# Moving a kernel's weight halves, and all that is allocated behind them, by 64 bytes

## The chip, the cores and the metric

The kernel runs on one core of a Trainium2 chip. The metric is the device time of one execution in microseconds. Two executions of the kernel before took 3491.16 and 3494.61 us, median 3492.89 us.

## The reference, cut to what matters

Two stacks of layers run on one sequence of 512 tokens with 1024 channels, all in fp32. The first stack has two layers, each with two SwiGLU feed-forward blocks, a hybrid mixer and a gate. The second has four mixers (a state-space one, two attentions, a gated one). Nearly all the arithmetic is products of an activation with a weight matrix:

```python
def swiglu(x, w_in, w_out):
    a, b = jnp.split(x @ w_in, 2, axis=-1)          # 1024 -> 2 x 2816
    return (jax.nn.silu(a) * b) @ w_out             # 2816 -> 1024
...
def hybrid_mixer(u, w_in, ...):
    z = u @ w_in
    ...
    return merged @ w_out
...
h = h + FFN_RES * swiglu(rmsnorm(h, g_ff1[i]), w_ff1_in[i], w_ff1_out[i])
h = h + hybrid_mixer(rmsnorm(h, g_mix[i]), w_in[i], ...)
```

## The kernel before, in words

Activations lie transposed: 128 channels on the partitions, one chunk per 128 channels, 512 tokens along the partition (a chunk is 2048 bytes of each partition). A product `x @ w` is computed in three terms, so that TensorE can take fp32 numbers in its faster one-pass form (fp32r): the weight is split into a high and a low half, the activation too, and the sum is high x high, high x low and low x high.

The class `Gemm` (L189) does all these products. Its unit is a block of up to 8 weight tiles of 128 x 128 (`UNIT_K`). For each unit:

- SyncE loads the weights into one of four slots of `RAW` (L251). It waits for `low_ready` first.
- ScalarE copies the slot into `WH`, rounded to fp32r: the high half (L287). It waits for the load and for `unit_done`, which TensorE gives when it has finished the unit that used this slot of `WH` and `WL` before. There are two slots of each.
- GpSimd subtracts: `WL = RAW - WH`, the low half (L265).
- TensorE does two matmuls for each of the unit's chunks with `WH` (L327 against the activation's high half, L328 against its low half), and then one for each chunk with `WL` (L336). Each loads a 128 x 128 weight tile (512 bytes of each partition) and streams 512 columns of the activation (2048 bytes) against it. 24 matmuls make a full unit.

```python
for c in range(k):
    ...
    e.matmul(out, m.WH[:, s, c, 0:t.cols], H[:, k0 + c, :], ...)     # L327
    e.matmul(out, m.WH[:, s, c, 0:t.cols], L[:, k0 + c, :], ...)     # L328
...
for c in range(k):
    mm = e.matmul(out, m.WL[:, s, c, 0:t.cols], H[:, k0 + c, :], ...) # L336
```

The activation's two halves `H` and `L` are one of several pairs. Products that read the residual stream use `UH` and `UL`. The second product of a feed-forward block uses `HH` and `HL`. Some others use `MH`/`ML`, `M2H`/`M2L`, `U2H`/`U2L`, `ZH`/`QL` and `PH`/`PL`. VectorE and ScalarE take the results out of PSUM and write the next activation; attention, norms and the state-space part (L1064, L1088, L1098 and others) are woven between the units. The order of the work on each engine is the order of a list of steps, written out; semaphores join the engines.

Buffers are allocated one behind the other in the order of the calls to `sb`. The pairs other than `UH`/`UL` lie in regions that are used again and again by later phases; all of these regions start behind the small constants that follow `WL`.

Of the kernel before, what the change touches and what calls it, by code (L numbers as in the profile page):

```python
# [16 lines left out]
P = 128  # L17
# [39 lines left out]
class Signal:  # L57


    def __init__(self, handle):  # L60
        self.sem = handle
        self.total = 0
# [56 lines left out]
class Machine:  # L119


    def __init__(self, nc, ctx):
        self.nc, self.ctx = nc, ctx
        sem = lambda n: Signal(ctx.enter_context(nc.semaphore(n)))
        self.raw_ready = [ctx.enter_context(nc.semaphore(f"raw_ready{i}")) for i in range(RAW_SLOTS)]
        self.high_ready = sem("high_ready")
        self.low_ready = sem("low_ready")
        self.unit_done = sem("unit_done")
        self.acc_free = [ctx.enter_context(nc.semaphore(f"acc_free{i}")) for i in range(2)]
        self.act_out = sem("act_out")  # L130
        self.splits = sem("splits")
        self.squares = sem("squares")
        self.stat = sem("stat")
        self.root = sem("root")
        self.vec = Order(ctx.enter_context(nc.semaphore("vec_order")))
        self.sca = Order(ctx.enter_context(nc.semaphore("sca_order")))
        self.units = 0
        self.tiles = 0
        self.act_tiles = self.act_out.reserve(2) + 2
        self.unit_k = []  # L140
        self.raw_total = [0] * RAW_SLOTS
        self.raw_value = []

        sb = self.sb
        self.X = sb("X", [P, DC, SEQ])
        self.UH = sb("UH", [P, DC, SEQ], F32R)
        self.UL = sb("UL", [P, DC, SEQ], F32R)
        self.RAW = sb("RAW", [P, RAW_SLOTS, UNIT_K, P])
        self.WH = sb("WH", [P, SPLIT_SLOTS, UNIT_K, P], F32R)
        self.WL = sb("WL", [P, SPLIT_SLOTS, UNIT_K, P], F32R)  # L150
        self.R = sb("R", [P, SEQ])
        self.TURN = sb("TURN", [P, 2, SEQ])
        self.ROOT, self.SQ = self.TURN[:, 0, :], self.TURN[:, 1, :]
        self.SS = sb("SS", [P, SEQ])
        self.PRE = sb("PRE", [P, 2, SEQ])
        self.FUN = sb("FUN", [P, 2, SEQ])
        self.T = sb("T", [P, SEQ])
        self.T2 = sb("T2", [P, SEQ])
        self.ONES = sb("ONES", [P, P])
        self.IDENT = sb("IDENT", [P, P])  # L160
        self.EPSC = sb("EPSC", [P, 1])
        self.ZERO = sb("ZERO", [P, 1])
        self.ps = ctx.enter_context(nc.psum_tensor("ps", [P, 8, SEQ], F32))
        self.WORK = self.ps[:, 7, :]


    def sb(self, name, shape, dt=F32, ctx=None):
        return (ctx or self.ctx).enter_context(self.nc.sbuf_tensor(name, shape, dt))
# [3285 lines left out]
```

## Time and profile before

| | |
|---|---|
| executions without profile | 3491.16 and 3494.61 us, median 3492.89 us |
| profiled execution, its own time: span from first to last instruction (no other time is told for it) | 3488.0 us |
| mean granted TensorE clock | 0.980 of full speed |
| TensorE matmul busy | 3342.4 us, 96% of the span, 16266 matmuls |
| weight loads busy | 2624.5 us, 75% |
| VectorE, ScalarE, GpSimd busy | 1846.4 us (53%), 1130.7 us (32%), 1384.8 us (40%) |
| DMA | 335.02 MB, mean 96 GB/s |

Read it so: a matmul's busy time is modelled and overlaps the next one's, so what a matmul costs is the distance from its start to the start of the next, not its duration. That distance is read from the view in order of time, or as a count of matmuls in a stretch in which TensorE is busy throughout.

### The profile page before, as it was taken

How to read it: one execution, taken by the hardware profiler on the slowest of the kernel's cores; microseconds unless marked ns; L12 is line 12 of the kernel's file. 1: busy time of each engine (PE TensorE's matmuls, PEld its weight loads, DVE VectorE, ACT ScalarE, POOL GpSimd, SP SyncE). 2: the span in 40 equal slices, each digit the busy share in tenths (PEclk: the TensorE clock that was granted, in tenths of full speed). 3: DMA queues.
4: the chain of work that ended last, by engine and by line, in shares of the span. 5: the costliest groups of instructions: out<-in, count | busy, mean ns of one | idle time of the engine just before them, and what ended most of it. 6: DMA issues, size and time to landing. Idle time of an engine off the chain costs nothing.

```text
span 3488.0 us, 43947 instructions
## 1 busy us (share of the span) xinstructions
PE 3342.4 (96%) x16266; PEld 2624.5 (75%) x16266; DVE 1846.4 (53%) x2926; ACT 1130.7 (32%) x1846; POOL 1384.8 (40%) x693
## 2 busy tenths in 40 slices
PE   9999999899999999999999999998999979998998
PEld 7888777678887688887767788876776656776676
DVE  5633378676433464334877643236445638574753
ACT  4222234422222322223443222223325643343332
POOL 4444464344444344445544444442242223322341
PEclk9999999999999999999999999999999989999999
DMA  5333332134423344233313442344641212321221
GB/s 144 97 111 92 97 91 61 58 116 140 130 86 104 100 128 135 88 100 89 78 43 95 127 131 88 95 147 139 198 121 55 61 49 64 64 46 58 87 84 47
DMA packets 632188, 335.02 MB, mean 96 GB/s; under 512 B 97773, under 2 KB 621678, under 8 KB 630478
## 3 DMA queue, kind: packets, MB, share of 16 engines
q1 hardware_dynamic: 607006, 285.75, 29.4%
q10 hardware_dynamic: 23680, 44.32, 3.4%
q0 software_dynamic: 1328, 2.62, 0.2%
q8 instruction: 110, 1.80, 0.2%
q14 instruction: 64, 0.52, 0.0%
HBM read 308.65 MB, written 23.98 MB: 95 GB/s over the span
## 4 chain that ended last, share of the span: by engine, by line
PE 84%; DVE 8%; issue 3%; ACT 3%; POOL 1%; ACTq 0%; DVEq 0%; POOLq 0%
PE ps L336 25%; PE ps L327 25%; PE ps L328 25%; PE ps L1098 1%; PE ps L1064 1%; PE ps L1088 1%; POOL WL L265 1%; PE ps L497 1%; DVE UL L816 1%; DVE T L825 1%; POOL YP L1825 0%; PE ps L3239 0%; DVE X L830 0%; DVE SS L429 0%; PE ps L2725 0%
## 5 line engine op out<-in xcount | busy, mean ns | idle before, releaser
L265 POOL TENSOR_TENSOR WL<-RAW,WH 128x1024 fp32r<-128x1024 f32 (+4 forms) x606 | 1294.4, 2137 | 2056.2 <-ACT WH L287 2056.0
L327 PE MATMUL ps<-UH,WH 128*128 128x512 f32 x3056 | 1227.8, 402 | 57.9 <-DVE UL L816 24.1
L328 PE MATMUL ps<-UL,WH 128*128 128x512 f32 x3056 | 1199.8, 393 | 0.0
L287 ACT ACTIVATE WH<-RAW 128x1024 fp32r<-128x1024 f32 (+4 forms) x605 | 570.9, 945 | 1224.5 <-PE ps L336 1174.8
L336 PE MATMUL ps<-UH,WL 128*128 128x512 f32 x3056 | 768.0, 393 | 4.5 <-POOL WL L265 4.5
L327 PEld LDWEIGHTS ps<-UH,WH 128*128 128x128 f32 x3056 | 577.3, 189 | 218.6 <-issue 38.4
L336 PEld LDWEIGHTS ps<-UH,WL 128*128 128x128 f32 x3056 | 571.2, 188 | 134.1 <-issue 8.4
L328 PEld LDWEIGHTS ps<-UL,WH 128*128 128x128 f32 x3056 | 577.9, 189 | 125.2 <-issue 7.4
L327 PE MATMUL ps<-HH,WH 128*128 128x512 f32 x704 | 279.2, 397 | 0.0
L328 PE MATMUL ps<-HL,WH 128*128 128x512 f32 x704 | 276.9, 393 | 0.0
L365 DVE TENSOR_TENSOR PRE<-ps,R 128x512 f32<-128x512 f32 x144 | 99.4, 691 | 291.0 <-PE ps L336 286.8
L1695 DVE TENSOR_TENSOR ps<-ps,R 128x512 f32<-128x512 f32 x88 | 61.6, 700 | 326.9 <-PE ps L336 326.1
L435 DVE SCALAR_TENSOR_TENSOR X<-ps,X 128x512 f32 x48 | 33.2, 691 | 338.9 <-PE ps L336 338.9
L1704 ACT ACTIVATE FUN<-PRE 128x512 f32<-128x512 f32 x88 | 55.6, 632 | 423.9 <-DVE PRE L365 423.9
L336 PE MATMUL ps<-HH,WL 128*128 128x512 f32 x704 | 185.0, 395 | 0.0
L327 PEld LDWEIGHTS ps<-HH,WH 128*128 128x128 f32 x704 | 132.1, 188 | 33.3
L336 PEld LDWEIGHTS ps<-HH,WL 128*128 128x128 f32 x704 | 132.2, 188 | 32.1
L328 PEld LDWEIGHTS ps<-HL,WH 128*128 128x128 f32 x704 | 132.2, 188 | 30.9
L1792 DVE SCALAR_TENSOR_TENSOR ps<-CA,PV,ps 128x512 f32<-128x512 f32 x168 | 127.0, 756 | 6.1
L1155 ACT ACTIVATE S<-ps,NM 128x128 f32<-128x128 f32 (+3 forms) x128 | 66.3, 524 | 86.3 <-DVE NM L1112 81.7
L1088 PE MATMUL ps<-IDENT,S 128*128 128x128 f32 x432 | 70.7, 294 | 24.6 <-ACT PT L1170 12.3
L1088 PEld LDWEIGHTS ps<-IDENT,S 128*128 128x128 f32 x432 | 49.7, 149 | 36.6 <-issue 15.8
(434 smaller groups left out, 3528.6 us busy)
## 6 DMA issues: line engine op xcount, KB each, us to landing
RAW<-w_ff_in SPq DMA_DIRECT2D x176, 512.0 KB, 3.8
RAW<-w_in SPq DMA_DIRECT2D x72, 512.0 KB, 3.9
RAW<-w_ff_out SPq DMA_DIRECT2D x64, 384.0 KB, 3.4
RAW<-w_ff_out SPq DMA_DIRECT2D x64, 320.0 KB, 3.1
RAW<-d_w_in SPq DMA_DIRECT2D x24, 512.0 KB, 3.8
CM<-cm_dram ACTq DMA_DIRECT2D x8, 1088.0 KB, 8.8
RAW<-b_w_in SPq DMA_DIRECT2D x17, 512.0 KB, 3.7
RAW<-w_out SPq DMA_DIRECT2D x16, 512.0 KB, 3.8
```

The source lines that it names most:

```text
L265: e.tensor_tensor(m.WL[:, s, 0:k, :], m.RAW[:, r, 0:k, :], m.WH[:, s, 0:k, :].bitcast(F32), ALU.subtract).then_inc(m.low_ready.sem, 1)
L287: e.activation(m.WH[:, s, 0:k, :], m.RAW[:, r, 0:k, :], ACT.Copy).then_inc(m.high_ready.sem, 1)
L327: e.matmul(out, m.WH[:, s, c, 0:t.cols], H[:, k0 + c, :], start=(x == 0 and c == 0), stop=False)
L328: e.matmul(out, m.WH[:, s, c, 0:t.cols], L[:, k0 + c, :], start=False, stop=False)
L336: mm = e.matmul(out, m.WL[:, s, c, 0:t.cols], H[:, k0 + c, :], start=False, stop=last)
L365: ins = t.pre(e, i, pre, ps) if t.pre else e.tensor_tensor(pre, ps, m.R[0:t.cols, :], ALU.mult)
L497: mm = e.matmul(m.ps[:, 7, :], m.ONES[:], self.renorm.squared(c), start=(c == 0), stop=(c == DC - 1))
L1088: mm = e.transpose(m.ps[:, 4 + a % 2, j * P:(j + 1) * P], self.buf.S[:, a % 4, j * P:(j + 1) * P], m.IDENT[:])
L1155: e.activation(B.S[:, c, 0:kk], m.ps[:, 2 + x % 2, 0:kk], ACT.Exp, bias=B.NM[:, c:c + 1], accum_out=B.RS[:, c:c + 1]).then_inc(m.exped.sem, 1)
L1695: e.tensor_tensor(m.WORK, ps, m.R[:], ALU.mult).then_inc(*g.frees())
L1704: act=None if half else (lambda e, i, pre, fun: e.activation(fun, pre, ACT.Silu))))
L1792: e.scalar_tensor_tensor(dst, src, wj, y, ALU.mult, ALU.add).then_inc(*v.next())
```

## The change

One tensor of 64 bytes per partition is allocated between `RAW` and `WH`. Nothing reads or writes it. No instruction is added, removed or moved; the addresses in those that touch `WH`, `WL` or anything behind them are 64 higher.

```diff
         self.UL = sb("UL", [P, DC, SEQ], F32R)
         self.RAW = sb("RAW", [P, RAW_SLOTS, UNIT_K, P])
+        sb("GAP_HALVES", [P, 16])
         self.WH = sb("WH", [P, SPLIT_SLOTS, UNIT_K, P], F32R)
         self.WL = sb("WL", [P, SPLIT_SLOTS, UNIT_K, P], F32R)
         self.R = sb("R", [P, SEQ])
```

Where buffers start in each partition, in bytes (the places follow from the order of allocation and the sizes):

| buffer | before | before, modulo 512 | after, modulo 512 |
|---|---|---|---|
| `X`, `UH`, `UL`, `RAW` | 16512, 32896, 49280, 65664 | 128 | 128 |
| `WH`, `WL` | 82048, 90240 | 128 | 192 |
| `R`, `TURN`, `SS`, `PRE`, `FUN`, `T`, `ONES`, `IDENT` | 98432 and on | 128 | 192 |
| start of the regions: `HH`, `XIN`, `G`, `UF`, `QB`, `QL`, `ZC`, `VF` | 122880 | 0 | 64 |
| `HL`, `MH`, `ML`, `M2H`, `M2L`, `U2H`, `U2L`, `ZH`, `PH`, `PL` | 167936, 163840, 180224 and others | 0 | 64 |
| `VM`, `VB` (regions of the second stack's attentions) | 204800, 161792 | 0 | 64 |
| `V`, `S`, `PT` of the first stack's attention | 205280, 213472, 221664 | 480 | 32 |

Every chunk is 2048 bytes and every weight tile 512 bytes, so these remainders hold for each chunk and each tile of a buffer.

## Rows read from the trace of the kernel before

**Rows 1.** The page: busy us and share, then granted clock in 40 slices.

```profile
PE 3342.4 (96%) x16266; PEld 2624.5 (75%) x16266; DVE 1846.4 (53%) x2926; ACT 1130.7 (32%) x1846; POOL 1384.8 (40%) x693
...
PEclk9999999999999999999999999999999989999999
```

**Rows 2.** The page: chain that ended last, shares by engine and line.

```profile
PE 84%; DVE 8%; issue 3%; ACT 3%; POOL 1%; ACTq 0%; DVEq 0%; POOLq 0%
PE ps L336 25%; PE ps L327 25%; PE ps L328 25%; PE ps L1098 1%; PE ps L1064 1%; PE ps L1088 1%; POOL WL L265 1%; PE ps L497 1%; DVE UL L816 1%; DVE T L825 1%; POOL YP L1825 0%; PE ps L3239 0%; DVE X L830 0%; DVE SS L429 0%; PE ps L2725 0%
```

**Rows 3.** Waits: engine, line, waited for: total us, times, longest.

```profile
POOL WL L265 <- ACT WH L287: 2056.0, 580, 38.3
ACT WH L287 <- PE ps L336: 1174.8, 386, 8.5
```

**Rows 4.** Stretches, TensorE alone: us, busy (matmuls), clock, DMA; `UH`, `HH` three times, `MH`, `M2H`.

```profile
156.00:256.00 100.00, 100.00 (x443) 1.00 0.37 113
266.00:366.00 100.00, 100.00 (x430) 1.00 0.31 94
1002.00:1102.00 100.00, 100.00 (x430) 1.00 0.32 93
1446.00:1546.00 100.00, 100.00 (x430) 1.00 0.32 94
710.00:747.00 37.00, 37.00 (x161) 1.00 0.29 85
2579.00:2606.00 27.00, 27.00 (x118) 1.00 0.38 98
```

**Rows 5.** L327 and L328 by tiles: matmul durations ns, minimum/median/maximum.

```profile
L328 PE MATMUL ps<-UL,WH x3056: 387/389/628, 10.5 to 3472.8; 128*128 128x512 f32 x190, 128*8 128x512 f32 x1
L327 PE MATMUL ps<-HH,WH x704: 392/398/398, 264.1 to 2297.4; 128*128 128x512 f32 x176
L328 PE MATMUL ps<-ML,WH x128: 390/393/404, 701.6 to 1926.5; 128*128 128x512 f32 x128
```

**Rows 6.** Order of time (start us, us, ...): `UH` products with weight tiles of 8 columns.

```profile
455.17 0.39 PE L327 MATMUL ps<-UH,WH 128*8 128x512 f32 x1
...
457.44 0.39 PE L327 MATMUL ps<-UH,WH 128*8 128x512 f32 x1
```

**Rows 7.** Order of time: `UH` products with weight tiles of 64 columns.

```profile
2937.07 0.39 PE L328 MATMUL ps<-UL,WH 128*64 128x512 f32 x1
...
2939.37 0.39 PE L328 MATMUL ps<-UL,WH 128*64 128x512 f32 x1
```

**Rows 8.** Order of time: `UH` products just after other work on TensorE.

```profile
3345.01 0.48 PE L327 MATMUL ps<-UH,WH 128*128 128x512 f32 x1
3345.32 0.40 PE L328 MATMUL ps<-UL,WH 128*128 128x512 f32 x1
...
3346.72 0.39 PE L328 MATMUL ps<-UL,WH 128*128 128x512 f32 x1
```

**Rows 9.** What ended idle time before L327, matmuls and weight loads: us, times.

```profile
  issue: 54.7, 96
  DVE UL L816: 48.1, 41
```

**Rows 10.** L1098 by tiles: matmul durations ns, first-stack attention and second-stack attention.

```profile
L1098 PE MATMUL ps<-PT,V x320: 272/273/476, 534.8 to 1827.6; 128*64 128x128 f32 x160
L1098 PE MATMUL ps<-TURN,VM x320: 272/273/476, 3025.9 to 3187.9; 128*64 128x128 f32 x160
```

**Rows 11.** Order of time, GpSimd: a low half's subtraction and its idle time before.

```profile
206.91 2.40 POOL L265 TENSOR_TENSOR WL<-RAW,WH 128x1024 fp32r<-128x1024 f32 x1 [4.40 <-ACT WH L287]
```

**Rows 12.** L1825, GpSimd by tiles: durations ns, minimum/median/maximum.

```profile
L1825 POOL TENSOR_TENSOR YP<-YP,FUN x32: 1266/1294/1472, 448.0 to 1817.0; 128x512 f32<-128x512 f32 x32
```

**Rows 13.** Groups by shape: line, tiles, count; busy us, mean ns; idle before.

```profile
L265 POOL TENSOR_TENSOR WL<-RAW,WH 128x512 fp32r<-128x512 f32 x32 | 42.6, 1334 | 78.6 <-ACT WH L287 78.6
```

**Rows 14.** DMA issues of the outputs: count, KB each, us to landing.

```profile
out<-ZD SPq DMA_DIRECT2D x8, 256.0 KB, 2.0
```

## The prediction

> **What bounds the kernel now.** I read the page first: TensorE is busy 96% of the span, at full clock in nearly all slices [rows 1], and the chain that ended last is TensorE for 84%, three quarters of it the three lines of the weight products [rows 2]. The waits say that the makers of the weight halves are early: GpSimd waits 2056 us for ScalarE's high half, ScalarE 1174.8 us for TensorE to give a slot back [rows 3]. So the time is a number of matmuls times the distance between their starts, and a change that only moves addresses matters if that distance depends on addresses.
>
> It seems to. In a stretch in which TensorE never idles, nearly two matmuls run at any moment, so I take 2 off each count. With `UH`/`UL` streaming, 441 matmuls take 100 us, 226.8 ns each. With `HH`/`HL` it is 428, 233.6 ns, in three stretches of different layers alike. `MH` has 159 in 37 us, 232.7 ns, and `M2H` 116 in 27 us, 232.8 ns. Each has the same shape, weights and full clock [rows 4]. The durations agree: 389 ns in the median for `UL`, but 392 to 398 for `HH`, and up to 404 for `ML` [rows 5]. The DMA's share is about the same, and these stretches lie beside different work of other engines. What divides the slow from the fast is the start of the streamed buffer: modulo 512 bytes, `UH` and `UL` start where `WH` and `WL` start, at 128; all the others start at 0, 128 bytes away from the weights.
>
> Three more readings bear on the cause. With weight tiles of 8 columns, so almost no weights read, `UH` steps by (457.44 - 455.17) / 10 = 227 ns [rows 6]: about 226.7 is the pace with nothing in the way. With tiles of 64 columns it steps by 230.0 ns [rows 7]. And after other work on TensorE the `UH` products run six steps at 1.40 / 6 = 233 ns [rows 8] before they are back at 227. So I read it as two reads of one engine, the streamed activation and the next weight tile, getting in each other's way, at a cost of some 6 ns a matmul; `UH` against `WH` falls into a pattern that avoids it, and buffers 128 bytes off never do.
>
> **The change, part by part.** *The `UH`/`UL` products.* `WH` and `WL` go to 192 modulo 512 and `UH`, `UL` stay at 128: the offset goes from 0 to 64 bytes. The trace has no product at 64. Below, the bound is 0: at the unobstructed pace there is nothing to gain. Nearest above are the rows at offset 128: +5.9, +6.0 and +6.8 ns. Between the ends I take +6.2, since what settles at offset 0 is the exception among the rows, and every other offset, and `UH` itself before it settles, is at 230 to 234. L327, L328 and L336 have 3056 such matmuls each, 9168. Some already run slowly after an interruption: the two commonest causes break the run 96 and 41 times [rows 9], others fewer; with nine or ten steps each I take 1500 off. 7670 x 6.2 ns = 48 us of TensorE time. How much of it is on the path: the chain holds 75% of 3488 = 2616 us of these lines, and all their matmuls (12528 with the other pairs, at about 228 ns) make 2860 us, so 0.91. That is **+43 us**.
>
> *The other pairs' products*, 3360 matmuls: both operands move by 64 bytes, the offset stays 128. Forecast 0. Bounds: if the place itself counts, they could fall to 226.8 (-6.2 x 3360 x 0.91 = -19 us) or rise by as much.
>
> *Attention and small products.* The same instruction reads `V` and `PT` at 480 modulo 512 in the first stack and `VM` and `TURN` at 0 and 128 in the second; minimum and median are 272 and 273 ns in both [rows 10]. Forecast 0.
>
> *GpSimd's subtraction* reads `RAW` and `WH`, until now at one offset. It takes 2.40 us and has 4.40 us idle ahead of it [rows 11]. GpSimd at other offsets (`YP` at 0, `FUN` at 128) takes 1294 ns for 512 columns, the subtraction 1334 [rows 12, 13]. Cost 0; it would need to take 2 us more before TensorE waited. ScalarE's copy is in the same position, with TensorE as what it waits for [rows 3].
>
> *DMA.* `RAW`, which takes most bytes, stays. The last transfers, `out` from `ZD`, land in 2.0 us [rows 14]; even a tenth more or less on the last of them would be 0.2 us, and I take 0.
>
> *If the products slow down*, what is late next is nothing: each unit gives the loaders and splitters 0.15 us more.
>
> The sum, against the profiled execution: 3488 + 43 = 3531 us. The median of the runs is 4.9 us above that span, so I forecast 3492.9 + 43 = **3536 us**, +1.2%.
>
> **A rule against this.** The rows show one matmul stream paced at 226.8 or 232.7 to 233.6 ns with all else alike [rows 4]. The Trainium skill, page "SBUF — State Buffer", section "Who interferes with whom", says that PE has two independent SBUF read ports, one for the moving operand and one for the weights, and that "PE and ACT never wait on anyone". By that rule no offset matters, the change costs 0 and the time is 3493 us. The durations of 389 against 398 ns speak against it, unless something other than the offset divides the two groups.
>
> **The rivals.**
> - *No change, 3493 us.* Either the offset must reach some size before it disturbs, or what counts is where the streamed buffer itself starts (128 good, 0 bad), and `UH` doesn't move. For it: `UH` finds its fast pattern after every interruption, so it is robust; and the trace has only two offsets. Against it: the pace of 64-column tiles, 230 ns from the same `UH`, which says that the weights' reading takes part. This case holds the page's rule too.
> - *Slower by over 2%.* Two obstructions per matmul in place of one: 2 x 6.2 x 9168 x 0.91 = +103 us, 3596 us. Its place is the `UH` products; it decides from 70 us / (9168 x 0.91) = 8.4 ns a matmul. For it: `ML` has single durations of 404, 14 ns over its fastest [rows 5]. Against it: no stretch averages above 233.6.
> - *Faster.* The place counts rather than the offset, and the other pairs settle as `UH` does now: -19 us, 3474 us. For it: nothing but that their present place is bad. A gain of 2% would need 70 us, more than the slow pairs have to give.
> - *The change doesn't do what it says.* If the allocator rounded the gap up or away, the offset would be another; 64 is a multiple of the 32 bytes by which small buffers are placed, so I give it nothing of its own.
>
> **How the numbers follow.** The forecast case has 0.60, no change 0.24, two obstructions 0.11, faster 0.05. The forecast case's own range is from 3.2 ns (64-column tiles) x 7670 x 0.91 = +22 us to 6.8 x 9168 x 0.91 = +57 us: 3515 to 3550 us. The range for 8 in 10 takes in no change as well, with a few us on either side: 3482 to 3558 us. It leaves out two obstructions and most of faster. About 2% is what a measurement of this kernel surely tells from no change: over 2% faster 0.01; within 2% all of no change, nearly all of faster and 0.56 of the forecast case, 0.84; over 2% slower 0.11 and the forecast case's tail, 0.15.
>
> **What would show it.** In the changed kernel's profile, the stretch from 156 us should hold 430 matmuls in 100 us, not 443, and `UL` durations should have medians of 392 to 398 ns. `HH` stretches should keep 430. TensorE stays at 96%, GpSimd's wait for ScalarE grows by about as much as the span. If the `UH` stretch holds 443, the offset of 64 is harmless and the forecast is wrong at its first step; if `HH` stretches change, the place counts and not the offset; if `UH` falls under 425, it is two obstructions.

## The result, and the profile after

The changed kernel takes **3533.5 us** in the median of two executions (3529.7 and 3537.4), against 3492.9 before: a ratio of 1.0114, 95% interval 1.0097 to 1.0131. The profiled execution has a span of 3535.6 us, 47.6 more than before, at the same mean granted clock, 0.98.

The page of the changed kernel, busy us and shares, then the granted clock in 40 slices:

```profile
PE 3394.1 (96%) x16266; PEld 2627.8 (74%) x16266; DVE 1851.3 (52%) x2926; ACT 1130.4 (32%) x1846; POOL 1383.1 (39%) x693
...
PEclk9999999899999999999999999999999989999998
```

TensorE's matmul time rose by 51.7 us with the same 16266 matmuls; nothing else moved by more than 5 us, and TensorE still has 96% [rows 1]. The page's chain that ended last:

```profile
PE 85%; DVE 8%; issue 3%; ACT 2%; POOL 1%; ACTq 0%; DVEq 0%; POOLq 0%
PE ps L337 26%; PE ps L328 26%; PE ps L329 25%; PE ps L1099 1%; PE ps L1065 1%; PE ps L1089 1%; POOL WL L266 1%; PE ps L498 1%; DVE UL L817 1%; DVE T L826 1%; POOL YP L1826 0%; DVE X L831 0%; PE ps L3240 0%; PE ps L1213 0%; DVE SS L430 0%
```

Every line is one later than before, because of the added line: L327, L328, L336 are now L328, L329, L337. The chain runs over the same three [rows 2]. The waits of the changed kernel:

```profile
POOL WL L266 <- ACT WH L288: 2104.5, 581, 38.3
ACT WH L288 <- PE ps L337: 1211.5, 387, 9.9
```

GpSimd's wait for ScalarE grew by 48.5 us, nearly the growth of the span, and ScalarE's for TensorE by 36.7 [rows 3]: the makers of the weight halves are as early as ever. Stretches of the changed kernel, TensorE alone (us, busy with the count of matmuls, clock, DMA share, GB/s):

```profile
156.00:256.00 100.00, 100.00 (x435) 1.00 0.36 110
180.00:250.00 70.00, 70.00 (x301) 1.00 0.38 118
276.00:376.00 100.00, 100.00 (x432) 1.00 0.31 94
1002.00:1102.00 100.00, 100.00 (x432) 1.00 0.30 90
1446.00:1546.00 100.00, 100.00 (x432) 1.00 0.29 87
```

The first stretch had 443 before [rows 4]. Its 435 hide part of the fall, since eight small transposes have slid into it:

```profile
159.58 1.04 PE L2502 MATMUL ps<-IDENT,CRAW 128*128 128x128 f32 x8
```

The second stretch has `UH` products alone: 301, where the kernel before had 311 in the same 70 us. The three `HH` stretches hold 432, against 430 [rows 4]; the first of them is 10 us later than there, where the kernel before has 430 too. Durations in the changed kernel (ns, minimum/median/maximum):

```profile
L329 PE MATMUL ps<-UL,WH x3056: 388/394/632, 9.9 to 3520.2; 128*128 128x512 f32 x190, 128*8 128x512 f32 x1
L328 PE MATMUL ps<-HH,WH x704: 389/393/405, 272.5 to 2333.8; 128*128 128x512 f32 x176
```

`UL` went from a median of 389 to 394 [rows 5]. And in order of time, eight `UH` and `UL` matmuls:

```profile
195.92 0.40 PE L328 MATMUL ps<-UH,WH 128*128 128x512 f32 x1
...
197.32 0.40 PE L328 MATMUL ps<-UH,WH 128*128 128x512 f32 x1
197.55 0.39 PE L329 MATMUL ps<-UL,WH 128*128 128x512 f32 x1
```

From 195.92 to 197.32 are six steps of 1.40 / 6 = 233 ns: the pace that the kernel before had only after an interruption [rows 8] is now the settled one.

### The profile page after: what moved, and what is told of

Read it like the earlier page. It is cut to its first block, busy times and chain, and to the rows that moved or that the text cites. A ratio compares the mean times of both kernels' runs of the same rounds, so it can differ in the third digit from the quotient of the medians.

```text
span 3535.6 us, 43947 instructions
## 1 busy us (share of the span) xinstructions
PE 3394.1 (96%) x16266; PEld 2627.8 (74%) x16266; DVE 1851.3 (52%) x2926; ACT 1130.4 (32%) x1846; POOL 1383.1 (39%) x693
## 4 chain that ended last, share of the span: by engine, by line
PE 85%; DVE 8%; issue 3%; ACT 2%; POOL 1%; ACTq 0%; DVEq 0%; POOLq 0%
PE ps L337 26%; PE ps L328 26%; PE ps L329 25%; PE ps L1099 1%; PE ps L1065 1%; PE ps L1089 1%; POOL WL L266 1%; PE ps L498 1%; DVE UL L817 1%; DVE T L826 1%; POOL YP L1826 0%; DVE X L831 0%; PE ps L3240 0%; PE ps L1213 0%; DVE SS L430 0%
## 5 line engine op out<-in xcount | busy, mean ns | idle before, releaser
L328 PE MATMUL ps<-UH,WH 128*128 128x512 f32 x3056 | 1244.4, 407 | 57.7 <-DVE UL L817 26.3
L329 PE MATMUL ps<-UL,WH 128*128 128x512 f32 x3056 | 1217.1, 398 | 0.0
L337 PE MATMUL ps<-UH,WL 128*128 128x512 f32 x3056 | 785.8, 398 | 4.3 <-POOL WL L266 4.3
L328 PEld LDWEIGHTS ps<-UH,WH 128*128 128x128 f32 x3056 | 578.4, 189 | 235.7 <-issue 39.2
L337 PEld LDWEIGHTS ps<-UH,WL 128*128 128x128 f32 x3056 | 571.6, 188 | 151.2 <-issue 8.5
L329 PEld LDWEIGHTS ps<-UL,WH 128*128 128x128 f32 x3056 | 579.5, 190 | 139.9 <-issue 6.3
L329 PE MATMUL ps<-HL,WH 128*128 128x512 f32 x704 | 278.1, 395 | 0.0
L328 PE MATMUL ps<-HH,WH 128*128 128x512 f32 x704 | 277.6, 394 | 0.0
L337 PE MATMUL ps<-HH,WL 128*128 128x512 f32 x704 | 184.6, 395 | 0.0
L329 PEld LDWEIGHTS ps<-HL,WH 128*128 128x128 f32 x704 | 132.6, 188 | 31.4
L337 PEld LDWEIGHTS ps<-HH,WL 128*128 128x128 f32 x704 | 132.6, 188 | 31.2
L328 PEld LDWEIGHTS ps<-HH,WH 128*128 128x128 f32 x704 | 132.5, 188 | 31.0
```

Source lines behind the costliest of these rows:

```text
L328: e.matmul(out, m.WH[:, s, c, 0:t.cols], H[:, k0 + c, :], start=(x == 0 and c == 0), stop=False)
L329: e.matmul(out, m.WH[:, s, c, 0:t.cols], L[:, k0 + c, :], start=False, stop=False)
```

## The experiments

All are the kernel before with an unused tensor allocated at some place, two with one more edit as well, and keep its line numbers unless said otherwise. I call **distance** how many bytes the start of the weight tile lies above the start of the streamed chunk, modulo 256. In the kernel before it is 0 for `UH`/`UL` and 128 for `HH`/`HL` and the other pairs; in the changed kernel it is 64 and 128. The kernel before was timed anew with each series of experiments, with medians of 3490.9, 3491.2 and 3492.8 us, and the ratios are to those. The steps are worked out from each trace's exact starts: the mean distance from one full 128x128 by 512 matmul to the next of the same pair, where it is under 300 ns, some 8600 for `UH`/`UL` and 2108 for `HH`/`HL`. The span is that of the profiled execution.

| kernel | distance, `UH`/`UL` | step ns | `HH`/`HL` step ns | median us | ratio to before (95%) | span us |
|---|---|---|---|---|---|---|
| before | 0 | 227.3 | 233.3 | 3492.9 | | 3488.0 |
| changed | 64 | 233.3 | 232.6 | 3533.5 | 1.0114 (1.0097 to 1.0131) | 3535.6 |
| all_64 | 0 | 227.3 | 233.3 | 3491.9 | 1.0006 (0.9996 to 1.0015) | 3489.0 |
| halves_256 | 256 = 0 | 227.3 | 233.3 | 3495.3 | 1.0009 (0.9998 to 1.0019) | 3492.6 |
| regions_128 | 0 | 227.3 | **226.7** at distance 0 | 3472.1 | 0.9945 (0.9929 to 0.9962) | 3472.1 |
| wl_64 | `WH` 0, `WL` 64 | 228.8, 233.7 | 232.8 | 3509.2 | 1.0053 (1.0036 to 1.0070) | 3510.4 |
| ul_64 | `UH` 64, `UL` 0 | see below | 233.3 | 3509.2 | 1.0053 (1.0037 to 1.0070) | 3507.6 |
| halves_32 | 32 | 233.3 | 232.9 | 3537.8 | 1.0139 (1.0122 to 1.0156) | 3535.1 |
| halves_96 | 96 | 234.2 | 232.9 | 3538.2 | 1.0130 (1.0111 to 1.0149) | 3539.5 |
| halves_128 | 128 | 232.6 | 232.6 | 3523.3 | 1.0098 (1.0081 to 1.0115) | 3519.8 |
| halves_448 | 448 = 192 | 229.2 | 232.4 | 3503.7 | 1.0033 (1.0019 to 1.0046) | 3502.3 |
| halves_224 | 224 | 233.3 | 233.3 | 3540.5 | 1.0142 (1.0125 to 1.0159) | 3536.8 |

**Does the place count, or the distance?** all_64 moves every buffer, `X` to the last, and keeps all distances.

```diff
-        self.X = sb("X", [P, DC, SEQ])
+        sb("GAP_X", [P, 16]); self.X = sb("X", [P, DC, SEQ])
```

> The same 64-byte tensor ahead of X, so that every buffer of the kernel moves by 64 bytes and every distance between a streamed buffer and the weights stays. Theory (the distance between the streamed activation and the weight tile sets the pace, modulo 512 bytes): the UH/UL products keep 226.7 ns a matmul, the time is that of the kernel before, 3493 us within 5. Rival (the place itself counts, each buffer modulo 128 or 256): UH now starts at 192 and the products slow down as in the changed kernel, about 3530 us.

Measured: 3491.9 us, no change. The same two windows of all_64 as in the kernel before:

```profile
156.00:256.00 100.00, 100.00 (x447) 1.00 0.36 112
266.00:366.00 100.00, 100.00 (x430) 1.00 0.32 95
```

The first holds 447 where the kernel before has 443, since eight small transposes (L2501) fall into it here; its step is 227.3 ns in both. `HH` keeps its 430 though it starts 64 bytes further on, and `UH` keeps its fast pace though it moved too. The place is out, for all that the kernel reads and writes.

**Do the slow pairs become fast when they are brought to distance 0?** regions_128 leaves `UH`, `WH` and `WL` where they are and puts 128 bytes ahead of the regions.

```diff
-        m.RS, m.RI = B.RS, B.RI
+        sb("GAP_REG", [P, 32]); m.RS, m.RI = B.RS, B.RI
```

> The kernel before with 128 bytes ahead of the regions that hold HH, HL, MH, ML and the other pairs, so that they too start where WH and WL start, modulo 512. WH, WL, UH and UL don't move. Theory of the distance: the 3360 matmuls of the other pairs go from 233 to 226.7 ns, -6.2 x 3360 x 0.91 = -19 us, 3474 us, faster than both kernels; the HH stretches hold 443 matmuls in 100 us in place of 430. Rival (two-read interference only by chance of a phase, or the use of the buffers makes HH slow): 3493 us.

Measured: 3472.1 us, faster than both kernels: 18.7 us under the 3490.9 of the kernel before in the same series. A window inside the `HH` products, in the kernel before and then in regions_128, and the `HH` durations of regions_128:

```profile
276.00:376.00 100.00, 100.00 (x430) 1.00 0.32 95
```

```profile
276.00:376.00 100.00, 100.00 (x443) 1.00 0.34 99
```

```profile
L327 PE MATMUL ps<-HH,WH x704: 389/389/389, 265.7 to 2287.3; 128*128 128x512 f32 x176
```

443 in place of 430, and all durations at 389 where they reached from 392 to 398 [rows 5]. Work, order, shape and DMA are those of before, so the 6.6 ns that these matmuls lost were owed to the distance.

**Only one of the two weight halves.** wl_64 puts the 64 bytes between `WH` and `WL`.

```diff
-        self.WL = sb("WL", [P, SPLIT_SLOTS, UNIT_K, P], F32R)
+        sb("GAP_WL", [P, 16]); self.WL = sb("WL", [P, SPLIT_SLOTS, UNIT_K, P], F32R)
```

> The 64 bytes between WH and WL: only the low half of the weights (and what lies behind) moves, WH stays where UH is modulo 512. Theory of the distance: L327 and L328 with UH and UL keep 226.7 ns, L336 goes to about 233, a third of the effect of the change: +14 us, about 3507 us. If a single displaced operand spoils the settled pattern for the whole unit (it takes some ten matmuls to settle, and a unit has 16 with WH and 8 with WL): nearly the whole effect, 3525 to 3535 us. Rival (the effect comes from WH alone, through ScalarE's writes or GpSimd's reads of it): 3493 us.

Measured: 3509.2 us. The durations of wl_64, `UH` against `WH` and the same `UH` against `WL`:

```profile
L327 PE MATMUL ps<-UH,WH x3056: 387/389/1415, 9.9 to 3494.8; 128*128 128x512 f32 x190, 128*8 128x512 f32 x1
```

```profile
L336 PE MATMUL ps<-UH,WL x3056: 388/398/801, 26.9 to 3496.9; 128*128 128x512 f32 x190, 128*8 128x512 f32 x1
```

One activation at one address is fast against one weight buffer and slow against the other. It takes both operands to make the slow pace. After each `WL` block the `WH` steps need some ten matmuls to settle: by their place in the block, the first seven are at 229.5 to 234.7 ns in the mean, those from the twelfth on at 226.7 or 226.8. That is why they are at 228.8 in the mean and not at 227.3.

**How does it go on with the distance?** Five kernels change only the size of the tensor ahead of `WH`; all else keeps its distance of 128. The edit for the first:

```diff
-        self.WH = sb("WH", [P, SPLIT_SLOTS, UNIT_K, P], F32R)
+        sb("GAP_WH", [P, 64]); self.WH = sb("WH", [P, SPLIT_SLOTS, UNIT_K, P], F32R)
```

> A gap of 256 bytes in place of 64 ahead of WH: distance 256 between UH and the weights. Theory of the distance modulo 512: slow, 3525 to 3540 us. If the pattern repeats every 256 bytes: 3493 us. If the disturbance grows with the distance: more than 3540 us. The place modulo 128 or 256 of every buffer is as before, so a rival that looks at the place alone expects 3493 us.

Measured: 3495.3 us, `UH` at 227.3 ns. I had expected the slow pace here, since I counted distances modulo 512, and missed by 30 us and more; what repeats is 256 bytes, as far as this one size shows.

> The kernel before with 32 bytes ahead of WH in place of 64: UH and UL are 32 bytes off the weights' halves, the other pairs keep their 128. Theory that any distance but a multiple of 256 bytes disturbs: about 3531 to 3535 us, the UH stretch steps by 232 to 234 ns. Rival (64 bytes is the smallest piece in which the two reads meet, so that 32 is as good as 0): 3491 us, 227 ns. Between the two, if the cost grows with the distance: 3500 to 3525.

> The kernel before with 448 bytes ahead of WH: the weights' halves are 192 bytes above UH modulo 256, which is 64 below. The other pairs keep their distance. Theory (distance modulo 256 bytes, either sign alike): 3530 to 3536 us. Rival (only a weight tile that lies 64 or 128 above the activation disturbs, one that lies below does not): 3491 us.

> The kernel before with 128 bytes ahead of WH: now UH too is at the distance that HH, MH and the others have had all along. Theory: UH, UL step like HH does, 233.3 ns in the mean with 237 and 229 in turn, and the time is that of the change, 3530 to 3538 us. Rival (what divides UH from the other pairs is something else than the distance, such as its buffer's length or the work beside it): UH stays at 227 and the time at 3491 us.

Measured: 3537.8, 3503.7 and 3523.3 us. Each kernel's 70 us of `UH` products alone, first the kernel before, then halves_32, halves_448 and halves_128:

```profile
180.00:250.00 70.00, 70.00 (x311) 1.00 0.39 122
```

```profile
180.00:250.00 70.00, 70.00 (x302) 1.00 0.38 118
```

```profile
180.00:250.00 70.00, 70.00 (x307) 1.00 0.40 123
```

```profile
180.00:250.00 70.00, 70.00 (x303) 1.00 0.40 123
```

32 bytes disturb as much as 64. For 448 my theory said 3530 to 3536 and its rival 3491; neither holds. With 128, `UH` is about as slow as `HH` is, as expected, but its steps alternate by about 2 ns (231.8 before an L327, 233.5 before an L328) and not between 237 and 229, and the time is 7 us under the range. So the size of the cost, unlike its presence, follows no rule that I had. The last two sizes test two rules made from these:

> The kernel before with 96 bytes ahead of WH. So far the UH, UL matmuls step by 227.3 ns in the mean with the weights 0 or 256 bytes above the activation, 233.3 at 32 and 64, 232.6 at 128, 229.2 at 192. Theory (the cost falls as the distance grows towards 256): 232.9 to 233.3 ns, 3523 to 3535 us. Rival (distances that are no multiple of 64 cost as 32 does): 233.3 ns and 3536 to 3540 us.

> The kernel before with 224 bytes ahead of WH. Theory (the cost falls as the distance grows from 128 towards 256): UH steps by 227.5 to 229 ns, 3492 to 3502 us. First rival (pieces of 64 bytes count, so 224 is as 192): 229.2 ns, 3504 us. Second rival (what is no multiple of 64 bytes costs as 32 does): 233.3 ns, 3538 us.

Measured: 3538.2 and 3540.5 us. The same 70 us of halves_96 and of halves_224:

```profile
180.00:250.00 70.00, 70.00 (x300) 1.00 0.38 118
```

```profile
180.00:250.00 70.00, 70.00 (x302) 1.00 0.39 121
```

A cost that falls towards 256 is refuted by 224: it takes 233.3 ns, and 192 beside it 229.2. What stands is the second rival: 32, 96 and 224, no multiples of 64, take 233.3 to 234.2 ns, and the multiples take 227.3, 233.3, 232.6 and 229.2 for 0, 64, 128 and 192.

**Is it the reading of the weights?** wl_8_narrow is the changed kernel (its line numbers) with weight tiles of 8 columns in L337; narrow_at_0 is the same edit in the kernel before. Both leave out low x high for most outputs. The edit shortens the weight load and, with it, narrows what the matmul writes: 8 partitions of PSUM in place of 128.

```diff
-                        mm = e.matmul(out, m.WL[:, s, c, 0:t.cols], H[:, k0 + c, :], start=False, stop=last)
+                        w = t.cols if last else 8; mm = e.matmul(m.ps[0:w, b, :], m.WL[:, s, c, 0:w], H[:, k0 + c, :], start=False, stop=last)
```

> This is the changed kernel (distance 64 between the streamed activation and the weights' halves) in which each matmul of L337, except the last of an accumulation, takes 8 of the 128 columns of its WL tile; that part of low x high is left out for 120 of 128 outputs. The streaming of the activation, the number of matmuls and the weights' halves being made stay. Theory (two reads of TensorE, the streamed activation and the next weight tile, get in each other's way unless their distance is a multiple of 256 bytes): with hardly any weights to read under it, a matmul steps by 227 ns again, about a third of all 12528 matmuls, less the last ones, some 3600 x 6.3 ns x 0.91 = 21 us less than 3533, so 3510 to 3517 us; the L327 and L328 matmuls stay near 233. Rival (the activation's stream alone is slow, whatever the weights): 3533 us, L337 stays at 233.

> The kernel before, at distance 0, in which each WL matmul (L336) except the last of an accumulation takes 8 of its tile's 128 columns, as in wl_8_narrow; low x high is left out for 120 of 128 outputs. Theory (the 8-column load only takes away reads that could disturb): UH, UL, WL stay at 227 ns, HH, WL falls from 233 to 229 to 231 as it did there by 1.3 ns, 3487 to 3491 us. Rival (a switch between short and long weight loads breaks the settled pace by itself, which would also be why wl_8_narrow won back only 9 us of 21): UH, WL at 229 to 231 ns, UH, WH too for some matmuls after each switch, 3500 to 3515 us.

Measured: 3524.1 us (1.0093, 1.0077 to 1.0110) and 3491.3 us (0.9995, 0.9985 to 1.0004). Durations in wl_8_narrow:

```profile
L337 PEld LDWEIGHTS ps<-UH,WL x3056: 85/88/331, 26.9 to 3512.6; 128*8 128x8 f32 x191
L337 PE MATMUL ps<-UH,WL x3056: 387/394/798, 26.9 to 3512.8; 128*8 128x512 f32 x191
```

And in narrow_at_0:

```profile
L336 PE MATMUL ps<-UH,WL x3056: 387/389/798, 26.8 to 3473.9; 128*8 128x512 f32 x191
```

At distance 64 the `WL` matmuls of `UH` step by 231.4 in place of 233.3 ns: the short tile gives back 1.9 ns of the 6, not all. I had expected 227 ns and 3510 to 3517 us, 21 us less than the changed kernel; 9 came (7 by the two ratios, each to the kernel before of its own series). The rival for that, that switching between long and short loads disturbs by itself, fell in narrow_at_0: at distance 0 they step by 227.0, and the time is that of before. There, in narrow_at_0, `HH` with `WL`, at distance 128, goes from 233.3 to 231.2 ns, as much as at 64.

The changed kernel itself, with no further edit, has products with tiles of 8 columns, the ones of [rows 6]:

```profile
464.64 0.39 PE L328 MATMUL ps<-UH,WH 128*8 128x512 f32 x1
...
466.95 0.39 PE L328 MATMUL ps<-UH,WH 128*8 128x512 f32 x1
```

Ten steps in 2.31 us are 231 ns each; at distance 0 they were 227. All 24 products of this tile, with `WH` and `WL`, stay at 231 ns in the mean, so it is neither a switch between short and long tiles nor a pace left over from the slower matmuls before them. A weight load of 8 columns isn't nothing: it lasts 88 ns, where one of 128 lasts 188. So the width of the weight tile has a part in the cost, the start distance the larger one. Whether the width counts through the load or through what is written was not told apart, and why 8 columns are enough to disturb stays open.

**Is it another engine, or the DMA?** No run was made for this; the two main traces answer it. Of the `UH`/`UL` steps, 1237 in the kernel before and 1342 in the changed one fall where VectorE, ScalarE and GpSimd are all idle. Their means are 226.8 and 233.3 ns. Where no DMA packet of this core is under way either, 520 and 544 steps are left, at 226.8 and 233.3 ns. The cost is there with TensorE alone at work, so the two operands that meet are TensorE's own.

**One of two.** ul_64 puts the 64 bytes ahead of `UL`: `UL` is at distance 0, `UH` at 64.

```diff
-        self.UL = sb("UL", [P, DC, SEQ], F32R)
+        sb("GAP_UL", [P, 16]); self.UL = sb("UL", [P, DC, SEQ], F32R)
```

> The kernel before with the 64 bytes ahead of UL: UL, WH, WL and all behind move together. UL (L328) is at distance 0 from WH; UH (L327, L336) has the weights 64 bytes above it, the distance of the changed kernel; the other pairs keep theirs. Theory (each matmul pays by its own pair, and one at distance 0 between two others does not recover): L327 at 233, L328 between 227 and 233, L336 at 233: 3520 to 3533 us. Rival (one matmul in two at distance 0 is enough to keep the pair of L327 and L328 settled): only L336 pays, 3505 to 3512 us as in wl_64.

Measured: 3509.2 us; the rival of the two holds. `UH` and `UL` in turn, in order of time:

```profile
196.52 0.39 PE L327 MATMUL ps<-UH,WH 128*128 128x512 f32 x1
196.75 0.39 PE L328 MATMUL ps<-UL,WH 128*128 128x512 f32 x1
...
197.88 0.39 PE L327 MATMUL ps<-UH,WH 128*128 128x512 f32 x1
```

Six steps in 1.36 us are 227 ns each: settled, although every second matmul is at distance 64. The trace's exact starts have 225 ns after most `UH` and 228 after most `UL`, 453 for the two; that is twice 226.5. The `WL` matmuls, with nothing at distance 0 among them, step by 232.3 ns. So a matmul does not pay simply by its own pair.

## Why the prediction was right

**The first step, distance 0 is the exception.** Right, and by the reason given: the offset between streamed activation and weights, not the place (all_64), with both operands taking part (wl_64, regions_128) and no other engine needed. That the two meet as reads is the plainest account of this; what in the reading they meet in was not shown. Its arithmetic modulo 512 was off: the pattern repeats every 256 bytes (halves_256), which changes nothing at 64. That 64 bytes would cost what 128 did had no row behind it, and there luck had a part: at 192 bytes the same reasoning gives the same +43 us, and halves_448 grew by 14.3.

Two readings behind the step did not hold. I took the 227 ns of the 8-column tiles [rows 6] for the pace with hardly any weights read, but it was the pace of distance 0: at 64 the same products step by 231 ns. And the 64-column tiles [rows 7] step by 230.3 ns (22 steps) at distance 0, both in the kernel before and in regions_128, and by 232.4 in the changed kernel. So distance 0 isn't enough for every width; why they don't settle wasn't found.

**The `UH`/`UL` term, +43 us.** I had 7670 matmuls x 6.2 ns x 0.91. Measured from 227.3 to 233.3 is 6.0 ns for some 8600 steps, 52 us of TensorE time where I had 48. I had taken off 1500 matmuls as slow already; a mean of 227.3 over a settled 226.7 leaves room for only some 800. The share on the path comes out at 0.94, not 0.91: the `HH` products give back 0.7 ns x 2108 = 1.5 us, and 47.6 / (52 - 1.5) = 0.94. The step was 3% too high, the count 11% and the share 3% too low, and the first made up for a part of the others. The span therefore grew by 47.6 us where the sum said 43; the medians, from two executions each, by 40.6. The forecast of +43 lies between them.

With that 0.94, which is fitted to the changed kernel, the same sum gives the other spans: +14 for halves_448 (measured +14.3), +22 for wl_64 (+22.4), +20 for ul_64 (+19.6), +48 for halves_32 (+47.1), +49 for halves_224 (+48.8). Two are off: halves_96, +55 with +51.5 measured, and halves_128, +42 with +31.8. Both ran less of their time at the lower clock: 120 and 111 us at 1.2 GHz, by the granted clock of their traces, against 140 in the kernel before. What TensorE loses there I estimate from the columns of the matmuls that start in those stretches: 34 and 31 us, against 39. That is 5 us where 4 are missing (halves_96), and 8 where 10 are (halves_128), so the clock is the likely cause of both gaps, by estimate alone.

**The other pairs, 0.** Right to 1.5 us, with a wrong test beside it. I wrote that a change in the `HH` stretches would show that the place counts. They went from 430 to 432 [rows 4], and all_64 shows that the place doesn't. `HH` keeps its distance of 128 in all but regions_128 and wl_64, and in the kernels with full tiles has one of two paces: 233.3 ns (before, all_64, halves_256, halves_224, ul_64) or 232.4 to 232.9 (changed, halves_32, halves_96, halves_128, halves_448). What selects it wasn't found.

**Attention, GpSimd, DMA, 0.** Right. L1099, which was L1098 [rows 10], in the changed kernel:

```profile
L1099 PE MATMUL ps<-PT,V x320: 272/273/477, 545.7 to 1857.3; 128*64 128x128 f32 x160
L1099 PE MATMUL ps<-TURN,VM x320: 272/273/324, 3071.1 to 3230.7; 128*64 128x128 f32 x160
```

GpSimd's subtraction, whose two inputs moved apart, keeps GpSimd at 1383.1 us in sum, against 1384.8 [rows 1].

**The rivals.** No change (0.24) fell with both its mechanisms: the offset needn't reach some size, since 32 bytes are enough, and it isn't the streamed buffer's own start, since `UH` stays where it was in the changed kernel and slows down. Two obstructions per matmul (0.11): no kernel had a mean step above 234.2 ns. Faster (0.05), in which the place lets the other pairs settle: they did settle at 226.7 ns and gave 18.7 us where 19 was worked out, but in regions_128, by distance, and not through this change. The span of regions_128 fell by 15.9 us.

**The rule.** Matmul steps of 227.3 and 233.3 ns that differ by nothing but where a buffer starts, with all other engines idle too, show TensorE held up by its own two operands. The Trainium skill, page "SBUF — State Buffer", section "Who interferes with whom", has PE with two independent read ports and says "PE and ACT never wait on anyone". No run here shows what the two reads meet in, so two ports may well be there; that they never get in each other's way doesn't hold in these runs.

## What to carry to other kernels

When matmuls follow each other without a gap, take the step from start to start for each pair of operands; two values for one shape are worth a look at the addresses. Here it paid to start the streamed activation and the weight tiles at the same remainder modulo 256, by padding alone: with all pairs so the kernel takes 3472 us, with one family of pairs off 3491, with all off 3533. Before any edit that shifts an allocation, and before reading a gain of about 1% from one, compare the distances of the operands that stream against each other. This was seen for one shape, 128x128 tiles of fp32r against 512 columns; tiles of 64 columns did not settle even at distance 0.

## What the runs showed that was not expected

- The cost isn't smooth in the distance: 224 bytes cost 6.0 ns a matmul, 192 only 1.9.
- One matmul in two at distance 0 keeps both at the settled pace (225 and 228 ns in turn, once they have settled).
- A weight tile of 8 columns, 32 bytes of each partition, still brings two thirds of the cost at distance 64 (4.1 of 6.0 ns) and none at distance 0.
- A weight tile of 64 columns steps by 230 ns even at distance 0.
- At one and the same distance of 128, `HH` has two settled paces, 0.4 to 0.9 ns apart, by layout.
